# Token mixing on eight cores: depthwise taps spread by share of the slot, LayerNorm's sums and the gating placed later

## The diff under test

The 62 tap steps of a tile are now spread by their share of the work from one lnsum to the next, not by a credit. lnsum is cut in three steps and stands after gb 3, qk 0 and qk 1; LayerNorm's later steps move on with it. t12 of a head, which multiplies the gates in and adds the branches, moves into the steps of the next head. The end of a slot has PV and nrm of the last head, and two of the transposes of the attention, ahead of the mixing products. The attention branch is gated by VectorE straight from the PSUM bank, and ScalarE's copy of it falls away; the three squares of lnsum use a tile more.

```diff
@@ -61,8 +61,8 @@
 
 PE_US = dict(ga=1.85, gb=1.85, qk=1.85, v=1.85, g0=1.85, g1=1.85, ao=0.95, co=0.95, mx=1.85, S=0.45, PV=1.4, turn=0.6,
              att_t=0.4, ls=1.8, lb=2.0)
-DVE_US = dict(u=0.7, nrm=0.65, t12=2.1, post=2.6, lnsum=4.2, lnst=1.0, lndg=1.2, lnap=1.4, uT=0.7)
-TAP_US = 1.37
+DVE_US = dict(u=0.7, nrm=0.65, t12=2.1, post=2.6, lnsum=1.4, lnst=1.0, lndg=1.2, lnap=1.4, uT=0.7)
+NTAP = 62
 
 
 def slot_steps(t):
@@ -71,10 +71,10 @@
     out = []
     late = {}
     if C:
-        late = {("gb", 1): [("lnsum", t - 1, 0)], ("qk", 1): [("ls", t - 1, 0), ("lnst", t - 1, 0)], ("qk", 2): [("lndg", t - 1, 0)],
-                ("qk", 3): [("lb", t - 1, 0)], ("qk", 4): [("lnap", t - 1, 0)], ("qk", 5): [("lnap", t - 1, 1)],
-                ("qk", 6): [("uT", t - 1, 0), ("lnap", t - 1, 2)], ("qk", 7): [("uT", t - 1, 1), ("lnap", t - 1, 3)],
-                ("v", 0): [("uT", t - 1, 2)], ("v", 1): [("uT", t - 1, 3)]}
+        late = {("gb", 3): [("lnsum", t - 1, 0)], ("qk", 0): [("lnsum", t - 1, 1)], ("qk", 1): [("lnsum", t - 1, 2)],
+                ("qk", 3): [("ls", t - 1, 0), ("lnst", t - 1, 0)], ("qk", 4): [("lndg", t - 1, 0)], ("qk", 6): [("lb", t - 1, 0), ("lnap", t - 1, 0)],
+                ("qk", 7): [("lnap", t - 1, 1)], ("v", 0): [("uT", t - 1, 0), ("lnap", t - 1, 2)],
+                ("v", 1): [("uT", t - 1, 1), ("lnap", t - 1, 3)], ("v", 2): [("uT", t - 1, 2)], ("v", 3): [("uT", t - 1, 3)]}
     if A:
         for cc in range(4):
             for kind in ("ga", "gb"):
@@ -107,25 +107,31 @@
             if i == 1 and h and A:
                 out.append(("PV", t, h - 1))
             out += S[i:i + 1]
+            if i == 1 and h and C:
+                out.append(("t12", t - 1, h - 1))
             if i == 2 and h and A:
                 out.append(("nrm", t, h - 1))
             if more and h in (2, 3, 4, 5) and i in (0, 3):
                 out.append(("pre" if i == 0 else "prex", t + 1, h - 2))
             if more and h == 7 and i in (1, 3):
                 out.append(("turn", t + 1, i // 2))
-        if C:
-            out.append(("t12", t - 1, h))
+    if C:
+        out.append(("t12", t - 1, 7))
+    if A:
+        out += [("PV", t, 7), ("nrm", t, 7)]
+    if more:
+        out.append(("turn", t + 1, 2))
+    if A:
+        out += [("att_t", t, 0), ("att_t", t, 1)]
     for b in range(4):
         if C:
             out += [("mx", t - 1, 2 * b), ("mx", t - 1, 2 * b + 1)]
             if b:
                 out.append(("post", t - 1, b - 1))
-        if more and b < 2:
-            out.append(("turn", t + 1, 2 + b))
-        if b == 0 and A:
-            out += [("PV", t, 7), ("nrm", t, 7)]
-    if A:
-        out += [("att_t", t, c) for c in range(3)]
+        if more and b == 0:
+            out.append(("turn", t + 1, 3))
+        if A and b == 1:
+            out.append(("att_t", t, 2))
     if C:
         out.append(("post", t - 1, 3))
     if t == 0:
@@ -138,21 +144,24 @@
     out = [("mod", 0, i) for i in range(4)]
     out += [(k, 0, b) for b in range(4) for k in ("pre", "prex")] + [("turn", 0, q) for q in range(4)]
     steps = [s for t in range(NT + 1) for s in slot_steps(t)]
-    credit, taps = 0.0, []
-    for s in steps:
-        if s[0] == "lnsum":
-            while taps and taps[0][1] == s[1]:
-                out.append(taps.pop(0))
-                credit -= TAP_US
-        out.append(s)
-        if s[0] == "u" and s[2] == 1:
-            taps += [("conv", s[1], k) for k in range(62)]
-            credit = max(credit, 0.0) if len(taps) > 62 else 0.0
-        credit = min(credit + PE_US.get(s[0], 0.0) - DVE_US.get(s[0], 0.0), 20.0)
-        while credit > 0 and taps:
-            out.append(taps.pop(0))
-            credit -= TAP_US
-    return out
+    at = {s: n for n, s in enumerate(steps)}
+    left = [PE_US.get(s[0], 0.0) - DVE_US.get(s[0], 0.0) for s in steps]
+    first = 0
+    for t in range(NT):
+        begin, end = at[("lnsum", t - 1, 2) if t else ("u", 0, 1)] + 1, at[("lnsum", t, 0)]
+        if t + 1 == NT:
+            end = at[("post", t - 1, 3)]
+        out += steps[first:begin]
+        total, done, gone = sum(left[begin:end]), 0.0, 0
+        for n in range(begin, end):
+            out.append(steps[n])
+            done += left[n]
+            while gone < min(NTAP, NTAP * done / total):
+                out.append(("conv", t, gone))
+                gone += 1
+        out += [("conv", t, k) for k in range(gone, NTAP)]
+        first = end
+    return out + steps[first:]
 
 
 ORDER = mix_order()
@@ -543,8 +552,10 @@
                         pe.wait_ge(s_stab, 2 * t + 2)
                     elif kind in ("g0", "g1"):
                         pe.wait_ge(s_tg, 2 * (8 * t + i) + (1 if kind == "g0" else 2))
-                    elif kind in ("ao", "co"):
-                        pe.wait_ge(s_pj, 2 * (8 * t + i) + (1 if kind == "ao" else 2))
+                    elif kind == "ao":
+                        pe.wait_ge(s_t12, 2 * (8 * t + i) + 1)
+                    elif kind == "co":
+                        pe.wait_ge(s_pj, 8 * t + i + 1)
                     elif kind == "mx":
                         pe.wait_ge(s_pn, 2 * (4 * t + i // 2) + 2)
 
@@ -756,15 +767,15 @@
                                 act.wait_ge(s_init, 8)
                             act.activation(out=Vr[:, (4 * t + i) % 8, :, 0:64], in_=dbank(use).rearrange("p (h d) -> p h d", h=8),
                                            func=AF.Identity).then_inc(s_v, 1)
-                        elif kind == "lnsum":
+                        elif kind == "lnsum" and i == 0:
                             act.wait_ge(s_conv, 124 * (t + 1))
                             if t:
                                 act.wait_ge(s_y, 8 * t)
-                            act.activation(out=L[:, 1, :], in_=cacc[:, (4 * t) % 6, :], func=AF.Square).then_inc(s_sq, 1)
-                            for cc in range(1, 4):
-                                if cc > 1:
-                                    act.wait_ge(s_sum, 6 * t + cc + 2)
-                                act.activation(out=L[:, 2, :], in_=cacc[:, (4 * t + cc) % 6, :], func=AF.Square).then_inc(s_sq, 1)
+                            for cc in range(3):
+                                act.activation(out=L[:, 1 + cc, :], in_=cacc[:, (4 * t + cc) % 6, :], func=AF.Square).then_inc(s_sq, 1)
+                        elif kind == "lnsum" and i == 1:
+                            act.wait_ge(s_sum, 6 * t + 4)
+                            act.activation(out=L[:, 2, :], in_=cacc[:, (4 * t + 3) % 6, :], func=AF.Square).then_inc(s_sq, 1)
                         elif kind == "lndg":
                             act.wait_ge(s_rs, 2 * t + 2)
                             if t:
@@ -812,13 +823,10 @@
                                 act.wait_ge(s_na, 8 * t + 8)
                             act.activation(out=tgs[i % 2][:, half, :], in_=dbank(use), func=AF.Tanh, scale=0.5,
                                            bias=dv[:, V_HGAB + half * 8 + i:V_HGAB + half * 8 + i + 1]).then_inc(s_tg, 1)
-                        elif kind == "ao":
-                            act.wait_ge(s_ao, 8 * t + i + 1)
+                        elif kind == "co":
+                            act.wait_ge(s_co, 8 * t + i + 1)
                             if t or i:
                                 act.wait_ge(s_t12, 2 * (8 * t + i))
-                            act.activation(out=L[:, 2, :], in_=dbank(use), func=AF.Identity).then_inc(s_pj, 1)
-                        elif kind == "co":
-                            act.wait_ge(s_co, 8 * t + i + 1)
                             act.activation(out=L[:, 3, :], in_=dbank(use), func=AF.Identity, bias=colv[:, O_BCO + i:O_BCO + i + 1]).then_inc(s_pj, 1)
                         elif kind == "mx" and i % 2:
                             j = 4 * t + i // 2
@@ -926,11 +934,12 @@
                             for cc in (2, 3):
                                 dve.wait_ge(s_sum, 6 * t + cc - 1)
                                 dve.tensor_tensor(out=L[:, 0, :], in0=L[:, 0, :], in1=a[cc], op=ALU.add).then_inc(s_sum, 1)
-                            for cc in range(1, 4):
+                        elif kind == "lnsum":
+                            for cc in ((1, 2), (3,))[i - 1]:
                                 dve.wait_ge(s_sq, 4 * t + cc + 1)
                                 if cc > 1:
                                     dve.wait_ge(s_sum, 6 * t + cc + 2)
-                                dve.tensor_tensor(out=L[:, 1, :], in0=L[:, 1, :], in1=L[:, 2, :], op=ALU.add).then_inc(s_sum, 1)
+                                dve.tensor_tensor(out=L[:, 1, :], in0=L[:, 1, :], in1=L[:, 3 if cc == 2 else 2, :], op=ALU.add).then_inc(s_sum, 1)
                         elif kind == "lnst":
                             dve.wait_ge(s_ls, t + 1)
                             if t:
@@ -972,12 +981,14 @@
```

(12 more changed lines are left out.)

## What the kernel has to compute

```python
def token_mixer(h, w_in, b_in, rel_bias, w_attn_o, w_dw, b_dw, g_ln, b_ln,
                w_conv_o, b_conv_o, w_mix_o):
    z = h @ w_in + b_in                      # 1024 -> 4608
    q, k, v, glu_a, glu_b, gate_a, gate_b = jnp.split(z, splits, axis=-1)
    a = chunked_rel_attention(q, k, v, rel_bias) @ w_attn_o   # 8 heads of 64, band of 9 chunks of 64 keys
    u = glu_a * jax.nn.sigmoid(glu_b)        # 512 channels
    u = causal_dwconv(u, w_dw, b_dw)         # 31 taps
    u = jax.nn.silu(layer_norm(u, g_ln, b_ln))
    cb = u @ w_conv_o + b_conv_o
    y = jax.nn.sigmoid(gate_a) * a + jax.nn.sigmoid(gate_b) * cb
    return y @ w_mix_o
# x = x + gt_m * rms_norm(token_mixer(rms_norm(x) * (1 + sc_m) + sh_m)); then x = x + gt_f * rms_norm(conv_ffn(...))
```

## The kernel as it stood

| what | value |
|---|---|
| time, median of 3 (lowest to highest) | 2,702.6 us (2,697.96 to 2,857.07) |
| the profiled execution: its own time, its span | 2,700.59 us, 2,699.2 us |
| busy of the span: PE, DVE, ACT, POOL | 74%, 65%, 44%, 15% |
| PE L594 (q and k products), idle ahead of it for ScalarE's G (L735), whole span | 177.7 us |
| DVE L918 (taps), 960 of them | 648.0 us, 744 ns each |
| DVE L979 (gate times projection, all in SBUF) | 686 ns each |
| DVE L1214 (second phase, reads PSUM, 128x511) | 743 ns each |
| first phase, about | 0 to 1,640 us |

### Its profile

One profiled execution on the slowest core, in us unless ns is written; L12 is line 12 of the kernel. 1 busy time (PEld: TensorE's weight loads), 2 busy tenths in 40 slices (PEclk: granted clock), 3 DMA queues, 4 the chain that ended last, 5 costly groups with the idle time before them and its releaser, 6 DMA issues. The chain is left out here.

```text
span 2699.2 us, 38056 instructions; the slowest of 8 cores (2683.8 to 2699.2 us)
## 1 busy us (share of the span) xinstructions
PE 2001.8 (74%) x10970; PEld 966.8 (36%) x11168; DVE 1748.8 (65%) x2670; ACT 1185.9 (44%) x2291; POOL 401.8 (15%) x771
## 2 busy tenths in 40 slices
PE   0367684976849768596782705999999999999997
PEld 0133342433425334253341302444434444444443
DVE  2166567685977859778597304858585767676673
ACT  0352452744637456273541303635353545444442
POOL 3000220000100000000000003222222222222211
PEclk9977677997979989798895957999999999999999
DMA  9806671533314233252330391020202020202011
GB/s 178 121 32 103 93 157 54 119 106 57 128 54 120 105 67 118 56 140 78 63 110 24 110 289 53 25 79 17 79 17 79 16 79 17 79 25 74 19 47 55
DMA packets 93913, 218.69 MB, mean 81 GB/s; under 512 B 30224, under 2 KB 52880, under 8 KB 92304
## 3 DMA queue, kind: packets, MB, share of 16 engines
q1 hardware_dynamic: 38304, 155.43, 17.0%
q0 software_dynamic: 44720, 43.52, 12.1%
q10 hardware_dynamic: 10688, 17.30, 2.0%
HBM read 219.38 MB, written 57.67 MB: 103 GB/s over the span
## 5 line engine op out<-in xcount | busy, mean ns | idle before, releaser
L1129 PE MATMUL ps_all<-sb_h2T,sb_wup 128*128 128x512 bf16 x2760 | 648.5, 387 | 74.1 <-DVE sb_acc L1217 68.8
L918 DVE SCALAR_TENSOR_TENSOR sb_cacc<-sb_u,sb_dv,sb_cacc 128x512 f32<-128x512 bf16 x960 | 648.0, 744 | 0.0
L1129 PEld LDWEIGHTS ps_all<-sb_h2T,sb_wup 128*128 128x128 bf16 x2816 | 270.0, 99 | 439.8 <-issue 154.6
L1180 ACT ACTIVATE sb_acc<-ps_all,sb_colv 128x512 f32<-128x512 f32 x352 | 273.1, 778 | 328.5 <-PE ps_all L1129 201.2
L1214 DVE SCALAR_TENSOR_TENSOR sb_acc<-ps_all,sb_colv,sb_acc 128x511 f32<-128x511 f32 x352 | 261.5, 743 | 122.7 <-ACT sb_tail L1184 121.1
L1144 PE MATMUL ps_all<-sb_wdn,sb_pr 128*128 128x512 bf16 x1376 | 306.7, 381 | 7.1 <-DVE sb_pr L1224 5.5
L1217 DVE SCALAR_TENSOR_TENSOR sb_acc<-ps_all,sb_colv,sb_acc 128x510 f32<-128x510 f32 x352 | 263.4, 748 | 38.7 <-DVE sb_acc L1214 2.8
L594 PE MATMUL ps_all<-sb_hT,sb_wA 128*128 128x512 bf16 x497 | 125.1, 411 | 178.7 <-ACT sb_G L735 177.7
L674 PE MATMUL ps_all<-sb_hT,sb_wg 128*128 128x512 bf16 x1012 | 250.9, 392 | 4.9 <-DMA sb_wg<-w_conv_o 3.2
L1144 PEld LDWEIGHTS ps_all<-sb_wdn,sb_pr 128*128 128x128 bf16 x1408 | 138.3, 98 | 173.2 <-issue 8.6
L1068 POOL TENSOR_TENSOR sb_acc<-sb_acc,sb_corr 128x2 f32<-128x2 f32 x352 | 116.5, 334 | 547.7 <-DVE sb_acc L1217 547.7
(11 more groups left out here) (146 smaller groups left out, 2480.7 us busy)
## 6 DMA issues: line engine op xcount, KB each, us to landing
sb_wg<-wgss SPq DMA_DIRECT2D x56, 768.0 KB, 4.3
sb_xin<-x SPq DMA_DIRECT2D x32, 512.0 KB, 4.2
sb_xres<-x SPq DMA_DIRECT2D x32, 512.0 KB, 4.7
x1s<-sb_xres SPq DMA_DIRECT2D x32, 512.0 KB, 3.3
sb_xpre<-x1s SPq DMA_DIRECT2D x32, 512.0 KB, 3.2
sb_xr<-x1s SPq DMA_DIRECT2D x32, 512.0 KB, 3.5
out<-sb_xr SPq DMA_DIRECT2D x32, 512.0 KB, 2.6
wupb<-w_up POOLq DMA_DIRECT2D x8, 1408.0 KB, 19.7
```

Of the source, the lines that this page charges most:

```text
L918: dve.scalar_tensor_tensor(out=a, in0=u2[t % 2][:, cc, k:k + T], scalar=wcol, in1=a, op0=ALU.mult, op1=ALU.add).then_inc(s_conv, 1)
L1129: mm = pe.matmul(ubank(g), lhsT=wup[:, dc, cch * 128:(cch + 1) * 128], rhs=h2T[t % 2][:, dc, :], start=(dc == 0), stop=(dc == 7))
L1180: act.activation(out=acc[g % 6][:], in_=ubank(g), func=AF.Identity, scale=colv[:, O_WFF + 88 + cch:O_WFF + 89 + cch], bias=colv[:, O_BFF + ...
```

## Timing with the edit

Faster: a run takes 6.1% less time than it did.

The kernel after takes 2,536.8 us (median of four executions; three of them 2,533.8 to 2,537.6 us). The ratio to before is 0.9391, 95% interval [0.9364, 0.9418]; on the 2,700.3 us of before, the mean of the two executions beside it that count, that is 2,536 us, or 164 us less.

What follows compares the result with a forecast made beforehand. It took VectorE's 127.08 us, 90% busy, to bound a steady slot: 120 us from slots 2 to 6, slot 7's 15, its flush's 41.9 and some 5 make about 180 off 2,702.6: 2,520 us, range 2,465 to 2,585.

Steps and rivals of the forecast that it cites:

- The main cause: Token mixer, steady slots: 42 leftover taps run in one 27.91 us block ahead of LayerNorm's sums; TensorE waits 29.7 us.
- the term for the other moves: Earlier gating, reordered tail and start of the first slots together: small, some 5 us of gain in the whole kernel.
- the reordered tail: New order at the end of a slot: small, within some 5 us shared with gating and the first slots.
- VectorE's 127 us is the floor: Steady slot: no tap is saved, so VectorE's busy 127.08 us, plus about 0.5 us for gates, is the floor.
- the new slot 142 us: Steady slots 2 to 6: about 142 us instead of 166, 24 us less each, 5 x 24 = 120 us.
- The slot taken for before: Steady slot of the kernel before, taken as 166 us, with VectorE busy 127.08 and TensorE 123.66 us.
- The 90%: VectorE's busy share assumed for the new steady slot, after 88% (63.26 of 72 us) in the gate stretch.
- The earlier gating: Gating of the branches in the token mixer: small, within some 5 us shared with tail and first slots.
- the start of the first slots: Beginning of the token mixer's first slots: small, within some 5 us shared with gating and tail.
- Slot 7 and the last flush: End of the tiles: slot 7 holds all last-tile taps and gives some 15 us; its 41.9 us flush goes.
- VectorE's gate from PSUM: Eight gate operations now reading PSUM: 743 ns against 686 ns each, about 0.5 us more per slot.

## Review

### Where the prediction was right, and which step of it failed

The prediction forecast 2,520 us with a range of 2,465 to 2,585 us, and faster with a chance of 0.94; the kernel takes 2,536 us, 0.9391 of before. The main cause is as forecast, and it is shown: before, 42 tap operations left over ran in one block of 27.9 us ahead of LayerNorm's sums, ScalarE stood at its first square, and TensorE waited up to 29.7 us in each of six slots (177.7 us in all). With the taps spread over the slot and nothing else changed the kernel took 2,551.5 us (ratio 0.9423), 5.8 of the 6.1%; with everything changed but the spreading it took 2,644.3 us (0.9762), and TensorE still waited 22 us a slot, only at another product. What failed is the term for the other moves, put at some 5 us in the whole kernel: the later sums and gates gave 6.7 us in every slot, and the reordered tail cost 5.2 us in every slot.

**No tap is saved, so VectorE's 127 us is the floor.** Right: VectorE was busy 127.2 us a slot before and 127.1 us after, while the slot fell from 168.0 to 145.5 us. The slot stays above this floor but leans on it: with 7.9 us of tap work left out of a slot, the slot fell by 5.7 us. It isn't the only limit, since with the tail of before and the same 127 us of VectorE's work the slot fell to 140.3 us.

**Spreading makes the new slot 142 us, with VectorE 90% busy, 24 us less than 166.** A miss in size, with a wrong reason. The slot taken for before was a short one of its core; the mean over slots 2 to 6 and all cores is 168.0 us. The 90% was taken from the 88% of the stretch with the gates, which has none of LayerNorm's chain (LayerNorm's sums and the products that spread its factors). Spreading alone gives 147.0 us, 86%, since TensorE then waits 4.7 us a slot for that chain and 3.9 us for the last gate. With LayerNorm's sums placed later too the slot is 141.6 us (89%), and with the later gates as well 140.3 us (90%).

**The earlier gating (it is later in the list, in fact; LayerNorm's later sums had no term of their own), the reordered tail and the start of the first slots are small, some 5 us of gain in the whole kernel.** This is the step that failed. The later place of LayerNorm's sums and the gates gave 6.7 us a slot, and the tail took 5.2 us of it back: with the end of the slot put back into the order of before, the changed kernel took 2,510.2 and 2,514.5 us (0.9278), 24 us less than 2,536. Three misses stood against each other: of the 24 us a slot spreading alone gave 21.0, LayerNorm's sums and the gates added 6.7, and the tail took 5.2, which leaves the 22.5 us measured. That the total came out near is in part luck.

How the tail costs: over slots 2 to 6 of all eight cores the 5.2 us are 2.2 us more idle time of TensorE and 3.0 us more busy time with the same products, at a mean granted clock of 0.95 against 0.97. In the one slot that was read closely TensorE waited 4.1 us in one piece for the first residual's bank and ran the 32 products behind it in 9.73 us, where 16 of them take 3.62 us at full clock; the granted clock of that slot's end was 0.83, against 0.94 with the old tail. The price holds beside the new gates; which of the moved steps has it stays open. At the start of that run the weight loads stand 0.43 us apart, twice the 0.216 us between products in a run at full clock, so this is the level of 1.2 GHz:

```profile
837.48 0.15 PEld L706 LDWEIGHTS ps_all<-sb_wmo,sb_yT 128*128 128x128 bf16 x1 [0.28 <-issue]
837.90 0.15 PEld L706 LDWEIGHTS ps_all<-sb_wmo,sb_yT 128*128 128x128 bf16 x1 [0.28 <-issue]
838.33 0.15 PEld L706 LDWEIGHTS ps_all<-sb_wmo,sb_yT 128*128 128x128 bf16 x1 [0.28 <-issue]
```

The Trainium skill, TensorE: Matmul & The Clock Gate, in "Wait — 56ns, not 53.3ns?", gives 426.7 ns from start to start of products of 512 columns at 1.2 GHz and 215.7 ns at 2.4 GHz; this trace agrees, with 0.43 us here and (3.62 - 0.38) / 15 = 0.216 us in a run of 16 at full clock.

**Slot 7 and the last flush give 15 + 42 = 57 us.** Some 7 us too high: it is 49.7 us for slots 7 and 8 and the changeover to the second phase. The last flush, 50 tap operations in 33.2 us, is gone, but the wait of 41.9 us behind it became 9.7 us and not nothing, since the last residuals and LayerNorm's sums still stand ahead of those products.

**VectorE's gate from PSUM costs 57 ns more.** Wrong, without weight: a gate operation takes 680 ns from PSUM and 685 ns from SBUF in this kernel, and with ScalarE's copy of the attention branch put back the ratio was 0.9388, as good as the 0.9391 without it. The estimate took the 743 ns of an operation that also takes its scalar from a tile; the taps do that too and take 744 ns from SBUF alone, so the 57 ns need not be PSUM's; no run here shows whether they are the scalar's. The Trainium skill, VectorE: DVE Perf Modes, in "Why PSUM operands drop a tier", has a PSUM operand hold fp32 work to the base rate. The equal times agree in so far as the operand from PSUM added nothing to the operation with both in SBUF.

### What to carry to other kernels

When one engine's filler work is placed by a running credit with a forced flush before its consumer, look at the flush: spreading it over the whole span between two consumers gained 5.8% here with no work saved. Take the share of busy time that a new order can reach from a stretch that has all the chains of the slot, not from its smoothest one (88% there, 86% in the whole). Judge each reordering that comes with a large gain by itself: here 5.2 us a slot were lost in a tail order inside a change that gained 22.5, and the total showed nothing of it.

### What the runs showed of the hardware that wasn't expected

A small change of order around short waits cost more in TensorE's clock than in the waits. The two kernels that differ only in the tail do the same products; over slots 2 to 6, as the mean of the eight cores, the one with the new tail has 2.2 us more idle time a slot and 3.0 us more busy time, at a mean granted clock of 0.95 against 0.97, and no wait in them is longer than about 5 us. What brings the clock down at each place wasn't tried by itself.

A low clock costs only where products run. In the kernel before, the slots with the wait of 29.7 us stand at 0.89, the lowest of all, yet TensorE is busy only 620.5 us in five of them, against 639.3 us at 0.94 in the kernel after: before, much of the low clock fell into the block of taps (0.72 in it), where TensorE was busy 9.6 of 34 us.
